# Remainder products two pieces behind the rounded ones in the layers of a 256-token network

## The diff under test

`unit` keeps a list of the pieces whose remainder product is still to come. It does the oldest one once more than two are in the list, so `by_lo` of piece i-2 follows `by_hi` of piece i, where it was piece i-1. At the unit's end two pieces are left in the list after the last one in the loop, and they are done one after the other. Nothing else is changed: the number of products, the four buffers of rounded weights, the places of the steps and ScalarE's order stay.

```diff
-            queue, behind = list(steps), None
+            queue, behind = list(steps), []
             for i in range(n):
                 while queue and queue[0][0] <= i:
                     queue.pop(0)[1]()
...
                 by_hi(base + i, v, first)
-                if behind:
-                    by_lo(*behind)
-                behind = (base + i, v, end)
-            by_lo(*behind)
+                behind.append((base + i, v, end))
+                if len(behind) > 2:
+                    by_lo(*behind.pop(0))
+            for piece_behind in behind:
+                by_lo(*piece_behind)
             for _, do in queue:
                 do()
```

## The computation

```python
for l in range(2):
    h = rmsnorm(x, norm_g[l])
    proj = h @ w_in[l]                      # 2048 x 5824
    ya = swa_attention(...)                 # 8 heads, 128 wide
    yb = mla_attention(...)                 # 4 heads, low rank
    yc = diff_attention(...)                # 4 heads, two softmaxes each
    y = concatenate([ya * silu(a_g), yb * silu(b_g), yc * silu(c_g)])
    x = x + y @ w_out[l]                    # 2048 x 2048
```

## The kernel as it stood

| | |
|---|---|
| time, median of 3 | 2356.42 us |
| profiled execution | 2361.73 us |
| its span | 2358.9 us |
| TensorE matmul busy | 2215.2 us (94%) |
| GpSimd busy | 956.6 us (41%) |
| ScalarE busy | 845.6 us (36%) |
| VectorE busy | 957.3 us (41%) |
| splits on GpSimd (L2250), 736 halves of pieces | 929.7 us, 1297 ns each |
| rounding on ScalarE (L2559), 368 pieces | 377.7 us, 1042 ns each |
| last `by_lo` matmul of the layers (L2338) begins at | 896.7 us |

### Its profile

The page is one execution under the profiler, slowest core; times in us unless marked ns, Lnnn a source line. Parts: engine busy times, 40 slices in busy tenths (PEclk is TensorE's granted clock), DMA queues, the critical chain, the costliest instruction groups (busy, mean ns, idle before and its releaser), DMA issues.

```text
span 2358.9 us, 31073 instructions
## 1 busy us (share of the span) xinstructions
PE 2215.2 (94%) x11961; PEld 1477.6 (63%) x11961; DVE 957.3 (41%) x2071; ACT 845.6 (36%) x1581; POOL 956.6 (41%) x763
## 2 busy tenths in 40 slices
PE   6999989999999997999999989999999999999997
PEld 5678778877877886878877774444444444444442
DVE  5565665456566475244437431221222222222223
ACT  4345555444455442543336532111111111111111
POOL 5576766976776695975554740000000000000000
PEclk9999999999999998999999989999999999999999
DMA  7777546888855674533324359999999999999996
GB/s 310 310 315 311 221 186 250 346 316 345 328 227 192 237 286 146 179 143 110 108 108 168 139 241 410 428 428 428 428 428 429 428 429 428 429 428 429 428 427 258
DMA packets 64589, 718.65 MB, mean 305 GB/s; under 512 B 7648, under 2 KB 8288, under 8 KB 14816
## 3 DMA queue, kind: packets, MB, share of 16 engines
q1 hardware_dynamic: 62688, 714.32, 74.2%
q10 hardware_dynamic: 1792, 2.84, 0.3%
HBM read 712.91 MB, written 4.22 MB: 304 GB/s over the span
## 4 chain that ended last, share of the span: by engine, by line
issue 41%; PE 16%; DVE 2%; DMA 1%; ACT 1%; DVEq 0%; POOLq 0%; POOL 0%; ACTq 0%
PE bank L394 6%; PE bank L448 2%; PE bank L404 2%; DMA weight_ring<-in_w_in_dram 1%; PE bank L458 1%; PE bank L545 0%; ACT w_hi_parts L2559 0%; PE bank L654 0%; PE bank L553 0%; PE bank L550 0%; PE bank L497 0%; PE bank L499 0%; PE bank L380 0%; PE bank L490 0%; DVE weight_ring L1204 0%
## 5 line engine op out<-in xcount | busy, mean ns | idle before, releaser
L2250 POOL TENSOR_TENSOR weight_ring_parts<-weight_ring,w_hi_parts 128x512 fp32r<-128x512 f32 (+2 forms) x736 | 929.7, 1297 | 387.8 <-ACT w_hi_parts L2559 385.2
L2559 ACT ACTIVATE w_hi_parts<-weight_ring 128x1024 fp32r<-128x1024 f32 (+2 forms) x368 | 377.7, 1042 | 390.0 <-PE bank L2338 189.3
L1559 POOL TENSOR_TENSOR rms_out<-rms_in,minus_half 128x2 f32<-128x2 f32 x2 | 1.4, 696 | 963.9 <-DVE rms_in L1905 950.8
L2985 DVE SCALAR_TENSOR_TENSOR weight_ring<-weight_ring,bank 128x512 f32<-128x512 f32 x384 | 241.3, 682 | 82.2 <-DMA weight_ring<-in_ada_w_dram 81.5
L1642 PE MATMUL bank<-weight_ring,qk_t 128*64 128x512 f32 x1024 | 227.4, 600 | 12.7 <-DMA weight_ring<-in_expert_w_up_dram 12.7
L2327 PE MATMUL bank<-w_hi_parts,h_t_parts 128*128 128x512 f32 (+1 forms) x768 | 214.5, 403 | 12.5 <-ACT w_hi_parts L2559 12.5
L2327 PE MATMUL bank<-w_hi_parts,x_res_parts 128*128 128x512 f32 (+1 forms) x768 | 200.1, 385 | 0.0
L2338 PE MATMUL bank<-weight_ring_parts,h_t_parts 128*128 128x512 f32 (+1 forms) x768 | 194.1, 382 | 0.0
L1642 PEld LDWEIGHTS bank<-weight_ring,qk_t 128*64 128x64 f32 x1024 | 77.7, 139 | 159.5 <-issue 159.5
L2327 PEld LDWEIGHTS bank<-w_hi_parts,h_t_parts 128*128 128x128 f32 x768 | 135.4, 192 | 42.6 <-issue 15.5
L2327 PEld LDWEIGHTS bank<-w_hi_parts,x_res_parts 128*128 128x128 f32 x768 | 141.9, 191 | 29.7
(11 more groups left out here) (482 smaller groups left out, 3365.6 us busy)
## 6 DMA issues: line engine op xcount, KB each, us to landing
weight_ring<-in_w_in_dram SPq DMA_DIRECT2D x64, 2048.0 KB, 8.7
weight_ring<-in_ada_w_dram SPq DMA_DIRECT2D x96, 1024.0 KB, 7.4
weight_ring<-in_expert_w_gate_dram SPq DMA_DIRECT2D x32, 2048.0 KB, 26.9
weight_ring<-in_expert_w_up_dram SPq DMA_DIRECT2D x32, 2048.0 KB, 18.3
weight_ring<-in_expert_w_down_dram SPq DMA_DIRECT2D x32, 2048.0 KB, 23.9
weight_ring<-in_w_out_dram SPq DMA_DIRECT2D x24, 2048.0 KB, 8.5
proj<-in_expert_w_gate_dram SPq DMA_DIRECT2D x16, 2048.0 KB, 26.8
proj<-in_expert_w_up_dram SPq DMA_DIRECT2D x16, 2048.0 KB, 16.0
```

The source lines that it names most:

```text
L2250: last = nc.gpsimd.tensor_tensor(weights(split, True)[:, at], weights(split, False)[:, at], rounded(split)[:, at].bitcast(f32), ALU.subtract)
L2559: A_(rounded(split), weights(split, False), ACT.Copy).then_inc(w_hi_ready, 1)
L2985: ins = V.scalar_tensor_tensor(w, w, 1.0, c_sums, ALU.mult, ALU.mult, accum_out=mod_parts[:, ph % 4, at:at + 1])
```

## Expected

TensorE was taken to bound the layers, 90% busy or more in nearly every slice. Stalls of 32 us, less some old waits and 1.4 us of gain, made about +28 us: 2384 us, range 2366 to 2402.

## Measured

The edit cost 2.0% of the run time.

The kernel takes 2405.69 us (median of 4 runs, 2403.3 to 2407.66) where the one before takes 2358.81 us beside it (median of 4, 2352.65 to 2363.95): 46.9 us slower, a ratio of 1.0205 with a 95% interval of 1.019 to 1.0221. In the profiled executions the last matmul of the two layers ends at 944.0 us, where it ended at 897.0; so the layers, where the change acts, lose 47.0 us. (The spans of these two executions differ by 41.9 us, 2358.9 to 2400.8: behind the layers the one profiled after was 5.1 us the faster, which is within the 11.3 us by which the four runs of the kernel before differ.) The mean granted clock of TensorE over the whole execution is 0.979 after and 0.980 before; in single units of the layers it differs, which has a small part in the loss.

A forecast was written before the change was run, and what follows sets the result against it.

The forecast's parts named there:

- Almost nothing to gain: TensorE in the layers: waits for remainders, 1.4 us in all, are nearly the whole gain of the change.
- The sum: Both layers: 18 x 1.8 = 32 us, less some of 8.1 us already waited, less 1.4: about +28 us.
- the 18 stalls: TensorE waiting about 1.8 us for ScalarE's rounding and copy, once in units 6 to 9, twice in 11 and 12, per layer.
- old waits: TensorE's existing waits at uses of the turned probabilities, 8.1 us in the layers; some of it comes off the cost.
- Weight loads: Loads in the layers whose slots come free later could add a few us; not in the sum.
- The way to the other side: ScalarE mostly rounds early or stalls absorb later waits; a quarter remains, near 2361 us; within 0.5% was given 0.13.

## Afterwards

### Why the prediction was right in its direction and mechanism, and wrong in its size

**The main cause, as forecast: ScalarE waits for a buffer that the change frees one rounded product later.** The forecast said that ScalarE rounds two pieces ahead before it copies the turned probabilities, that this rounding needs the buffer of the piece four earlier, and that the buffer comes free with that piece's remainder product, which the change puts directly ahead of the use of the copy. The trace shows the chain: remainder product, rounding (1.06 us), copy (0.58 us), and TensorE idle for 1.78 us, where before the copy was ready 1.75 us ahead of its use (it ended at 625.89 and its use began to load at 627.64). Three kernels settle it. With the products as they were and only ScalarE's wait made that much longer, the time was 2403.2 us, as slow as the change (2405.69). With the change and a wait for the buffer's true readers in its place it was 2366.82 us, 0.4% over the kernel before, and with the change and the copies ahead of the later rounding 2363.52 us, 0.2% over it. The Trainium skill, page "Perfetto Trace Analysis", section "Optimization Strategy", says that the same gap coming back on the engine that should be saturated can mean too few buffers. The gap is there, 16 waits for copies of 1.72 to 1.78 us each; but the buffers were enough: with the same four counted as free once they had been read, the layers lost 5.3 us in place of 47.0.

**Almost nothing to gain: right.** The forecast took TensorE's 1.4 us of waits for remainders as nearly the whole gain. After the change they are 3.9 us. More room for a remainder did not help; GpSimd's input, the rounded piece, came later too (GpSimd's waits for it went from 385.2 to 410.0 us).

**The count and the size of the forecast stalls: right.** 18 were forecast, at 1.8 us each, 32.4 us. The trace has them, in the units that were named: 16 waits for copies and 2 behind the step of y, 31.9 us in all (29.1 us of waits for copies, less two of 0.6 us in unit 7 that weren't forecast, and 4.0 us behind y), 1.77 us each.

**The sum: wrong. It ended at +28 us, and +47 was measured, over the range's upper end of 2402 us.** The failed step is that the 18 stalls were taken for the whole cost, with 4 us off for old waits and the gain. They came to 29.3 us net of old waits, much as forecast; four terms that the sum put at nothing came to 17.7 us. In the trace the account is:

| term | us |
|---|---|
| the 18 stalls | +31.9 |
| old waits at the same places that they take in (0.6 in unit 9 and 0.7 in unit 11, both layers) | -2.6 |
| other idle time of TensorE, units 7 to 10 | +5.5 |
| TensorE's restarts in units 6 to 9, 11 and 12, not in the idle time | +3.8 |
| unit 10 beyond its idle time, at a lower granted clock | +2.6 |
| outside units 6 to 12 | +5.8 |
| layers, 944.0 against 897.0 | +47.0 |

*Other work behind ScalarE.* Only copies were counted, but squares and exponentials stand behind the same wait. In unit 8 of the second layer the late squares hold up VectorE, which then reads the scores late, and TensorE waits for the bank of the scores:

```profile
716.49 1.06 ACT L2560 ACTIVATE w_hi_parts<-weight_ring 128x1024 fp32r<-128x1024 f32 x1 [4.06 <-PE bank L2338]
...
717.80 0.36 ACT L2656 ACTIVATE rope_q<-bank,row_rec 128x128 f32<-128x128 f32 x1
...
718.28 0.17 DVE L2806 TENSOR_SCALAR rms_in<-sum_sq 128x2 f32<-128x2 f32 x1 [6.02 <-ACT rope_q L2656]
...
721.05 0.68 DVE L2893 SCALAR_TENSOR_TENSOR p_buf<-dist,bank 128x512 f32<-128x512 f32 x1
...
721.78 1.13 PE L2388 MATMUL bank<-qk_t 64*128 64x256 f32 x4 [1.33 <-DVE p_buf L2893]
```

That is 1.33 us in each layer, 2.7 us; the two further waits in unit 7 are 1.2 us, waits for remainders in unit 9 are 1.0 us, and unit 10, where 5.5 us of old waits for copies give way to 6.1 us more for VectorE, has 0.6 us.

*Old waits.* The forecast took some of the 8.1 us of old waits for copies as already paid, and 2.6 us were. Two thirds of them (5.5 us) stood in unit 10, where no new stall was forecast, and came back there as waits for VectorE.

*Restarts.* A unit grows by more than TensorE's idle time does: unit 6 by 1.99 us with one wait of 1.78 us. In units 6 to 9, 11 and 12 of both layers there are 20 more waits, and the units grew by 3.8 us more than the idle time, 0.19 us for each. The starts show most of it: before, the remainder product of unit 6 was followed by the next work 0.91 us after its start (626.95 to 627.86), and ahead of the wait it is booked with its full 1.07 us. The Trainium skill, page "Perfetto Trace Analysis", section "Tensor Engine Instruction (MATMUL, LD_WEIGHTS)", says that the end of a matmul in a profile is computed and not observed. So the growth of 1.99 us, taken from start to start, is measured, and only its parts, 1.78 us idle and 0.21 us booked as busy, hang on such an end.

*Unit 10 and the granted clock.* Four waits of 5.1 us together became a single one of 5.4 us in this unit. Before, the granted clock was 1.00 all through it, in both layers; after the change it is 0.91. In the first layer TensorE stood in that wait from 312.8 to 318.2 us; at 315.2 the clock fell to 0.50, the lower level of 1.2 GHz, and at 322.0, with products running again, it was back at 1.00. The products right behind the wait ran at the lower level. Before:

```profile
315.67 1.13 PE L2389 MATMUL bank<-qk_t 128*128 128x256 f32 x4 [1.02 <-DVE p_buf L2894]
316.45 1.28 PE L2327 MATMUL bank<-w_hi_parts,h_t_parts 128*128 128x512 f32 x4
```

After:

```profile
318.17 2.08 PE L2390 MATMUL bank<-qk_t 128*128 128x256 f32 x4 [5.36 <-DVE p_buf L2895]
...
319.68 2.27 PE L2327 MATMUL bank<-w_hi_parts,h_t_parts 128*128 128x512 f32 x4
```

The unit grew by 1.5 us in the first layer and 1.7 in the second, with 0.3 us more idle time in each. In the kernel whose buffers are freed by their readers the same unit took 35.38 us in the first layer at a clock of 1.00 and 36.95 us in the second at 0.95, with 4.9 us idle in both. (Before, this unit of the first layer lies in the sixth slice of the page, which at 8 tenths is under 90% as the first is.)

*Outside units 6 to 12.* One piece that can be followed is unit 13 of the first layer, 2.0 us. There the column sum that VectorE adds to x ends with a remainder product, so it is ready a rounded product later; ScalarE squares that sum before it rounds the unit's last piece, and TensorE waits for that piece:

```profile
426.92 1.29 DVE L3022 TENSOR_TENSOR x_res<-x_res,bank 128x512 f32<-128x512 f32 x2 [3.93 <-PE bank L2338]
...
428.89 0.63 ACT L2572 ACTIVATE proj<-x_res 128x512 f32<-128x512 f32 x1 [3.63 <-DVE x_res L3022]
...
430.13 1.99 ACT L2560 ACTIVATE w_hi_parts<-weight_ring 128x1024 fp32r<-128x1024 f32 x2
...
431.32 1.17 PE L2327 MATMUL bank<-w_hi_parts,y_parts 128*128 128x512 f32 x4 [1.71 <-ACT w_hi_parts L2560]
```

This is what the later products cost by themselves, and it is small: the unit is 1.96 to 1.99 us longer in all three kernels that have them (the change, and the two that take its wait away) and not longer at all in the one with the later wait alone. The rest of the 5.8 us lies in the first units of both layers and in the last unit, and goes up and down among the kernels by 1 to 3 us a unit. In unit 2 that is the granted clock: TensorE is idle there for 2.56 us in all five kernels and both layers, and the unit takes 29.24 us at 1.00, 30.85 to 30.93 at 0.94 and 32.1 to 32.3 at 0.89 (the change: 1.3 us shorter in the first layer, 1.2 us longer in the second). The other units weren't taken apart, and their cause stays open. Weight loads, which the forecast let add a few us, do not show as a longer wait: in the layers ScalarE stood 69.8 us for landing weights of the wide product before and 48.5 us after.

**The way to the other side did not come.** The forecast allowed that ScalarE would have most roundings done early, so that a quarter of the stalls remained. ScalarE had waited for the buffer at 115 roundings before and did so at 152 after.

### What to carry to other kernels

Before an order on one engine is moved, look up what counts the moved instruction as done: here a remainder product gave back a buffer that it doesn't read, and the wait for it stood ahead of other work in another engine's queue. The slack of every consumer behind that wait is to be compared with the shift, not the slack of the wait itself; ScalarE's wait for the buffers grew by 174 us, and what cost was the 1.8 us by which each copy came too late. A sum of stalls wants an allowance for the restart of TensorE after each (3.8 us here), for what else stands in the delayed queue (5.5 us), and for products that run at a lower granted clock behind a long wait (2.6 us).

### What was not expected of the hardware

A wait of TensorE costs about 0.2 us more than the idle time that the profile shows for it: unit 6, alike but for one wait of 1.78 us, takes 28.46 us in place of 26.47, in both layers. And a mean granted clock that is alike over the whole execution (0.980 and 0.979) hid that the clock of unit 10 was 0.91 in place of 1.00, in both layers.
